# Seven groups of TensorE transposes in the head of a decoder layer done by DMA transposes

## What was changed

Seven groups of eight transposes leave TensorE: q and k of tile 4, the mix of tiles 2 and 3, and x1 of tiles 0, 1, 2 and 3. With them go seven copies on ScalarE. Ten DMA transposes are added to SyncE's queue, between the loads of the gate and ple weights and behind them. The order of TensorE, ScalarE and VectorE changes at some places: on ScalarE the casts of the ple weight now stand ahead of the square of tile 3's output (`sq2(3)`), and on TensorE the scores of tile 4 come after its state update and half of tile 1's output projection.

```diff
@@ sync_program
-            for k in range(4):
+            for k in range(3):
                 piece(PI["gate", k])
+            qD(4)
+            kD(4)
+            piece(PI["gate", 3])
+            mixD(2)
+            mixE(2)
             e.wait_ge(sem["mixa"], 4)
-            for k in range(4, 8):
+            for k in range(4, 6):
                 piece(PI["gate", k])
+            mixD(3)
+            mixE(3)
+            for k in range(6, 8):
+                piece(PI["gate", k])
+            x1D(0)
             for k in range(2):
                 piece(PI["ple", k])
+            x1D(1)
             load_xT(5)
             load_rope(5)
             load_p(2)
             load_p(3)
+            x1D(2)
+            x1D(3)
             store_y(0)
@@ tensor_program
             z(4, "su")
-            e.wait_ge(sem["mixa"], 2)
-            qktr(4, PTB[3])
             z(4, "rg")
-            e.wait_ge(sem["mixTa"], 2)
-            mixtr(2)
             e.wait_ge(sem["ot"], 4)
             out_half(0, G[0], 0)
-            e.wait_ge(sem["mixTa"], 3)
-            mixtr(3)
             out_half(0, G[1], 1)
+            e.wait_ge(sem["mixa"], 3)
+            state(4)
+            out_half(1, G[2], 0)
             e.wait_ge(sem["mixa"], 4)
             scores(4, G[4])
-            state(4)
-            out_half(1, G[2], 0)
             e.wait_ge(sem["S"], 5)
             out_half(1, G[3], 1)
             o(4, G[4])
             e.wait_ge(sem["bt"], 1)
             out_half(2, G[0], 0)
             out_half(2, G[1], 1)
-            x1tr(0)
             z(4, "sg")
             e.wait_ge(sem["bt"], 2)
             out_half(3, G[2], 0)
             out_half(3, G[3], 1)
-            e.wait_ge(sem["x1Ta"], 1)
-            x1tr(1)
             e.wait_ge(sem["bt"], 3)
             gate(0, PAIR_A)
             e.wait_ge(sem["rga"], 5)
             e.wait_ge(sem["sga"], 5)
-            e.wait_ge(sem["x1Ta"], 2)
-            x1tr(2)
             ple(0, PAIR_Z)
             e.wait_ge(sem["bt"], 4)
             gate(1, PAIR_B)
             e.wait_ge(sem["th"], 1)
             ple(1, PAIR_A)
-            e.wait_ge(sem["x1Ta"], 3)
-            x1tr(3)
             e.wait_ge(sem["yg"], 1)
             gate(2, PAIR_Z)
@@ scalar_program
             mixTa(1)
             cast("out", 6)
-            mixTa(2)
             sua(4, zb(4, "su"))
             table(AF.Silu, 3)
-            qkTa(4, PTB[3])
-            mixTa(3)
+            cast("gate", 1)
             sq2(0, PAIR_A)
-            cast("gate", 1)
+            rga(4, zb(4, "rg"))
             cast("gate", 3)
             sq2(1, PAIR_B)
-            rga(4, zb(4, "rg"))
             cast("gate", 5)
             sq2(2, PAIR_A)
+            cast("gate", 7)
             sga(4, zb(4, "sg"))
-            x1Ta(0)
-            cast("gate", 7)
+            cast("ple", 0)
+            cast("ple", 1)
             sq2(3, PAIR_B)
-            cast("ple", 0)
-            x1Ta(1)
-            cast("ple", 1)
             sbf(4)
             th(0, PAIR_A)
-            x1Ta(2)
             th(1, PAIR_B)
-            x1Ta(3)
             th(2, PAIR_Z)
@@ vector_program
             ln(4)
+            S(4)
             sc(4, G[4])
-            S(4)
             vx(4)
```

More of the change, by code:

```diff
@@ L74 @@
         "xt z_q z_k z_v z_sv z_su z_rg z_sg qk sc u o sgu mixtr out x1tr gate ple qp us "
-        "sq tab vb qkTa sva sua rga sga sbf mixTa sq2 x1Ta x1D qkD mixD mixE th castA castP "
+        "sq tab vb qkTa sva sua rga sga sbf mixTa sq2 x1Ta x1D x1D0 x1D1 x1D2 x1D3 qkD qkD4 mixD mixDE2 mixDE3 mixE th castA castP "
         "identb xtD rab bns ln svn vx scd S gns gagg ot bias mixa bt xs x1 yg y castD qm vm usd "
@@ L124, in rot_n @@
     return 8 + 2 * (p - 4) + (b == "k")
-def x1_n(p):
-    return p if p < 4 else 4 + p - (NPOS - 2)
 def mix_n(p):
-    return p if p < 5 else 5 + p - (NPOS - 2)
+    return p if p < 2 else 2 if p == 4 else 3 + p - (NPOS - 2)
 def qk_n(p):
-    return min(p, 5)
+    return min(p, 4)
 def batch(i):
@@ L393, in x1D @@
                 e.wait_ge(sem["x1"], p + 1)
-                e.dma_start_transpose(out=T[p].A, in_=flat(T[p].QK)).then_inc(sem["x1D"], 16)
+                e.dma_start_transpose(out=T[p].A, in_=flat(T[p].QK)).then_inc(sem["x1D%d" % p if p < 4 else "x1D"], 16)
             def qD(p):
@@ L400, in qD @@
                 e.wait_ge(sem["rot"], rot_n(p, "q") + 1)
-                e.dma_start_transpose(out=c.QK[:, 0:4, :], in_=c.QR).then_inc(sem["qkD"], 16)
+                e.dma_start_transpose(out=c.QK[:, 0:4, :], in_=c.QR).then_inc(sem["qkD4" if p == 4 else "qkD"], 16)
             def kD(p):
@@ L406, in kD @@
                 e.wait_ge(sem["rot"], rot_n(p, "k") + 1)
-                e.dma_start_transpose(out=c.QK[:, 4:8, :], in_=c.KR).then_inc(sem["qkD"], 16)
+                e.dma_start_transpose(out=c.QK[:, 4:8, :], in_=c.KR).then_inc(sem["qkD4" if p == 4 else "qkD"], 16)
             def mixD(p):
@@ L412, in mixD @@
                 e.wait_ge(sem["mixb"], p + 1)
-                e.dma_start_transpose(out=c.A[:, 4:8, :], in_=c.KRB).then_inc(sem["mixD"], 16)
+                e.dma_start_transpose(out=c.A[:, 4:8, :], in_=c.KRB).then_inc(sem["mixDE%d" % p if p < 4 else "mixD"], 16)
             def mixE(p):
@@ L418, in mixE @@
                 e.wait_ge(sem["mixa"], p + 1)
-                e.dma_start_transpose(out=c.A[:, 0:4, :], in_=c.VX).then_inc(sem["mixE"], 16)
+                e.dma_start_transpose(out=c.A[:, 0:4, :], in_=c.VX).then_inc(sem["mixDE%d" % p if p < 4 else "mixE"], 16)
             def us_load(b):
@@ L648, in scores @@
                 c = T[p]
-                if 4 < p < LAST:
+                if p == 4:
+                    e.wait_ge(sem["qkD4"], 32)
+                elif 4 < p < LAST:
                     e.wait_ge(sem["qkD"], 32 * (p - 4))
@@ L737, in out_half @@
                 c = T[p]
-                if n == 0:
+                if n == 0 and p in (2, 3):
+                    e.wait_ge(sem["mixDE%d" % p], 32)
+                elif n == 0:
                     e.wait_ge(sem["mixTa"], mix_n(p) + 1)
@@ L764, in out @@
                 out_quarter(p, G[1], 1, range(4), False)
[L766 to L771, removed]
             def gate_half(p, bank, n):
                 c = T[p]
-                if 3 < p < LAST - 1:
+                if p < 4:
+                    e.wait_ge(sem["x1D%d" % p], 16)
+                else:
                     e.wait_ge(sem["x1D"], 16 * (p - 3))
-                else:
-                    e.wait_ge(sem["x1Ta"], x1_n(p) + 1)
                 for k in range(8):
@@ L997, in x1tr_half @@
                 if i == LAST:
-                    e.wait_ge(sem["x1Ta"], 5 + n)
+                    e.wait_ge(sem["x1Ta"], 1 + n)
                 for k in range(4):
@@ L1003, in gate_quarter @@
             def gate_quarter(i, bank, n, kh):
-                e.wait_ge(sem["x1Ta"], (5 if i == u else 7) + kh)
+                e.wait_ge(sem["x1Ta"], (1 if i == u else 3) + kh)
                 for k in range(4 * kh, 4 * kh + 4):
@@ L1057, in sq @@
                 e.wait_ge(d_x[c.s], 16 * (c.use + 1))
-                if 4 < p < 8:
-                    e.wait_ge(sem["x1tr"], p - 3)
-                elif p > 7:
+                if 4 < p < 9:
+                    e.wait_ge(sem["x1D%d" % (p - 5)], 16)
+                elif p > 8:
                     e.wait_ge(sem["x1D"], 16 * (p - 7))
@@ L1142, in sq2 @@
                 e.activation(out=flat(c.A), in_=pair, func=AF.Square, accum_out=c.ssq2).then_inc(sem["sq2"], 1)
-            def x1Ta(p):
-                e.wait_ge(sem["x1tr"], x1_n(p) + 1)
-                e.activation(out=T[p].A, in_=PTv, func=AF.Copy).then_inc(sem["x1Ta"], 1)
             def th(p, pair):
@@ L1286, in x1Ta_half @@
             def x1Ta_half(i, n):
-                e.wait_ge(sem["x1tr"], (5 if i == u else 7) + n)
+                e.wait_ge(sem["x1tr"], (1 if i == u else 3) + n)
                 e.activation(out=T[i].A[:, 4 * n:4 * n + 4, :], in_=XTv[n], func=AF.Copy).then_inc(sem["x1Ta"], 1)
```

## The computation

```python
h = rms_norm(x, norm_pre)
z = h @ w_in                      # 1024 -> 3584: su sv sg rq rk rv rg
a_out, v_rows = spatial_gating(gelu(su), gelu(sv), sgu_w, sgu_b, sgu_ln)
a_out = silu(sg) * a_out
q = rotary(rq, pos); k = rotary(rk, pos) * RET_DK ** -0.5
o, s_final = retention(q, k, rv, s0)          # 4 heads of 128
b_out = silu(rg) * group_norm(o)
mix = concatenate([a_out, b_out]) @ w_out     # 1024 -> 1024
x = x + rms_norm(mix, norm_post)              # called x1 below
x = x + sigmoid(x @ w_ple_gate) * (p @ w_ple_proj)
```

## Baseline

| | |
|---|---|
| time, median of 3 | 405.07 us |
| the profiled execution | 404.14 us |
| its span (slowest core) | 402.5 us |
| TensorE busy | 384.3 us, 95% |
| VectorE busy | 296.2 us, 74% |
| ScalarE busy | 229.6 us, 57% |
| GpSimd busy | 218.4 us, 54% |
| share of TensorE on the chain that ended last | 79% |
| DMA queue of SyncE, share of 16 engines | 64.8% |

### Its profile

The page is one execution under the profiler, slowest core; times in us unless marked ns, Lnnn a source line. Parts: engine busy times, 40 slices in busy tenths (PEclk is TensorE's granted clock), DMA queues, the critical chain, the costliest instruction groups (busy, mean ns, idle before and its releaser), DMA issues.

```text
span 402.5 us, 8188 instructions; the slowest of 8 cores (399.3 to 402.5 us)
## 1 busy us (share of the span) xinstructions
PE 384.3 (95%) x2280; PEld 187.4 (47%) x2280; DVE 296.2 (74%) x644; ACT 229.6 (57%) x383; POOL 218.4 (54%) x314
## 2 busy tenths in 40 slices
PE   4799999999999999999989989999999999999994
PEld 4444455555544444444434434444444444445442
DVE  3446859968887686868676876878796969778766
ACT  4456559787834846565554634565554655663542
POOL 1345778995395374766655271736446361818320
PEclk9699999999999999999999999999999999999999
DMA  7999989998449854568595598878776875720202
GB/s 191 321 328 290 329 267 279 304 294 255 121 130 216 263 131 129 116 158 146 153 158 145 103 163 220 204 196 199 184 227 145 191 180 112 204 68 5 77 0 106
DMA packets 65227, 73.51 MB, mean 183 GB/s; under 512 B 38048, under 2 KB 45216, under 8 KB 65184
## 3 DMA queue, kind: packets, MB, share of 16 engines
q1 hardware_dynamic: 62880, 70.90, 64.8%
q0 software_dynamic: 2304, 2.10, 4.5%
HBM read 52.92 MB, written 13.63 MB: 165 GB/s over the span
## 4 chain that ended last, share of the span: by engine, by line
PE 79%; DVE 6%; DMA 5%; issue 4%; ACT 2%; POOL 2%; SPq 0%; POOLq 0%; DVEq 0%; ACTq 0%
PE ps_z L634 31%; PE ps_g L782 11%; PE ps_g L749 10%; PE ps_g L604 6%; PE ps_z L604 5%; PE ps_g L743 4%; DMA s_x<-x 2%; PE ps_g L798 2%; PE ps_t L604 2%; DMA s_xt<-s_qk 1%; DMA s_xt<-s_kr 1%; PE ps_g L722 1%; DVE s_ba L1465 1%; PE ps_g L654 1%; DVE s_x L1468 1%
## 5 line engine op out<-in xcount | busy, mean ns | idle before, releaser
L634 PE MATMUL ps_z<-s_win,s_xt 128*128 128x512 bf16 x672 | 153.1, 379 | 0.0
L634 PEld LDWEIGHTS ps_z<-s_win,s_xt 128*128 128x128 bf16 x672 | 64.0, 98 | 71.4
L782 PE MATMUL ps_g<-s_wgate,s_xt 128*128 128x512 bf16 x208 | 48.6, 379 | 1.2 <-DMA s_xt<-s_qk 1.2
L1738 POOL TENSOR_TENSOR s_stat<-s_stat 128x4 f32<-128x4 f32 x17 | 5.3, 312 | 64.7 <-DVE s_stat L1428 64.7
L749 PE MATMUL ps_g<-s_wout,s_xt 128*128 128x512 bf16 x160 | 36.3, 379 | 1.8 <-DMA s_xt<-s_kr 1.8
L1156 ACT ACTIVATE s_ba<-ps_g 128x1024 f32<-128x1024 f32 x14 | 14.3, 1024 | 39.9 <-PE ps_g L782 39.9
L1131 ACT ACT_TABLE_LOAD x27 | 34.6, 1283 | 0.5
L782 PEld LDWEIGHTS ps_g<-s_wgate,s_xt 128*128 128x128 bf16 x208 | 19.5, 98 | 23.6 <-issue 2.2
L1475 DVE SCALAR_TENSOR_TENSOR s_ba<-s_ba,ps_g 128x1024 f32<-128x1024 f32 x15 | 18.3, 1220 | 15.4 <-ACT s_ba L1156 15.4
L1724 POOL TENSOR_TENSOR s_vh<-s_vb,s_cf 128x512 bf16<-128x512 bf16 x15 | 22.9, 1529 | 11.5 <-ACT s_vb L1087 11.5
L1142 ACT ACTIVATE s_xt<-ps_g 128x1024 bf16<-128x1024 f32 x14 | 14.3, 1024 | 23.9 <-PE ps_g L749 20.9
(11 more groups left out here) (242 smaller groups left out, 760.1 us busy)
## 6 DMA issues: line engine op xcount, KB each, us to landing
s_x<-x SPq DMA_DIRECT2D x16, 512.0 KB, 5.1
yp<-s_x SPq DMA_DIRECT2D x14, 512.0 KB, 3.9
s_stage<-w_in SPq DMA_DIRECT2D x13, 512.0 KB, 13.2
s_xst<-xT SPq DMA_DIRECT2D x13, 512.0 KB, 6.4
s_ba<-w_in SPq DMA_DIRECT2D x6, 512.0 KB, 13.0
s_wgate<-w_in SPq DMA_DIRECT2D x6, 512.0 KB, 12.8
s_stage<-st SPq DMA_DIRECT2D x10, 256.0 KB, 4.5
ss_out<-s_stage SPq DMA_DIRECT2D x10, 256.0 KB, 5.3
```

The costliest lines, as they stand in the source:

```text
L634: m = e.matmul(out=Z[n % 2], lhsT=T[p].A[:, k, :], rhs=win[:, k, nb * 512:(nb + 1) * 512], start=(k == 0), stop=(k == 7))
L782: m = e.matmul(out=bank, lhsT=c.A[:, k, :], rhs=wgate[:, k, n * 512:(n + 1) * 512], start=(k == 0), stop=(k == 7))
```

## Measured

Run time went up by 1.5%.

| | before | after |
|---|---|---|
| time, median of 6 | 405.06 us | 410.29 us |
| lowest and highest of the 6 | 403.69 to 405.74 | 408.05 to 412.83 |
| ratio, 95% interval | | 1.015 (1.0125 to 1.0175) |
| the profiled execution | 404.14 us | 412.83 us |
| its spans, all cores | 399.3 to 402.5 us | 400.6 to 411.3 us |

A forecast was written before the change was run, and what follows sets the result against it. TensorE was taken to bound the kernel where the change acts; of at most 3.15 us removed, a middle gain of 1.2 us between 0.4 and 1.9 was kept, giving 403.9 us, range 402.0 to 406.2 us.

The forecast's parts named there:

- seven groups of 0.45 us, 3.15 us in all, leave TensorE: On TensorE: each group of eight transposes holds it 0.45 us; seven go, so at most 3.15 us leave the path.
- Four of the seven groups stood ahead of the end of tile 3's output projection, so that would end 1.8 us earlier: On TensorE: with four groups gone ahead of it, tile 3's output projection was to end 1.8 us earlier.
- The chain from the ple load over its casts and tile 3's square: Late ple load, casts, then tile 3's square: chain was to end at 113.9, tile 2's gate starting about 0.4 us earlier.
- the 1.9 us: Case of ple loads landing 1.5 us sooner, in a less crowded queue: tile 2's gate would start 1.9 us earlier.
- The loop behind is fed by TensorE throughout and should keep that gain: In the loop behind tile 2's gate: the gain of 1.2 us was to last.
- The rival that was named: Ten transfers crowd the queue during gate and ple loads; casts and square 3 us later, about 407 us; slower: chance 0.20.

The follow-up runs named there:

- the ple weight out of the way: The changed kernel with both ple loads issued ahead of the transfer of x1 of tile 0 and their casts behind tile 3's square; 407.33 us, ratio 1.0065.

## Afterwards

### Why the prediction was wrong

The prediction said 403.9 us, 1.2 us faster; the kernel took 410.29 us against 405.06, a ratio of 1.015 (1.0125 to 1.0175).

The main cause is that what TensorE waits for came late: squares on ScalarE, and the scales that GpSimd computes from them, stood in their lists behind casts of weights that had not landed. The change did this in two ways. It put the cast of a gate piece ahead of tile 0's square and both ple casts ahead of tile 3's, and its own transfers made the loads leave later, by 1.8 to 5.2 us on the slowest core. An engine works its list in order, so VectorE, and then TensorE, waited. On the slowest core tile 3's square ran at 109.06 us, 3.5 us after its projection had ended; before, on core 7, it started 0.1 us after. The Trainium skill, PSUM — Partial Sum Buffer, section "Engine vs sequencer instructions", says that the queues of ScalarE, VectorE and GpSimd are strict FIFO; the 3.5 us of this square agree.

How much of the loss the order on ScalarE is, two runs show. With nothing but that order put back, the changed kernel took 407.26 us instead of 410.29; it is 0.8% slower than the kernel before instead of 1.5%, or 3.1 us instead of 5.2 against the medians beside each. So this order is two fifths to half of the loss. With only x1 of tiles 0 to 3 by transfer, and q, k and the mix transposed by TensorE as before, the same edit took 410.17 us to 405.97, 1.4% to 0.4%, over two thirds of that kernel's loss. GpSimd's part was read from the timelines and not tested: with ScalarE's order back, tile 0's gate still waited 0.8 to 1.7 us.

What is left of the whole change's loss with ScalarE's order back arises behind tile 2's gate. Every core came to that gate after 39.45 to 40.82 us from the start of tile 4's q projection, where before it was 41.00 or more. Then the scores of tile 5 waited 0.5 to 3.5 us for the transfer of k on seven cores of eight, and the three cores that waited over 3.2 us were the three slowest of the profile (404.5 to 407.1 us; the others 399.2 to 403.1).

Point by point:

- That seven groups of 0.45 us, 3.15 us in all, leave TensorE was right. They all stood between tile 4's q projection and tile 2's gate. On the slowest core four new waits in that stretch sum to 5.19 us; less 3.15 that is 2.04 us, and the stretch grew by 2.1 to 2.3. With only x1 by transfer and ScalarE's old order, four groups (1.8 us) went and the stretch became shorter on every core, by 0.2 to 1.8 us.
- "Four of the seven groups stood ahead of the end of tile 3's output projection, so that would end 1.8 us earlier" is the step that failed. From the start of tile 4's q projection it ended after 31.49 us on the slowest core, after 31.21 on the same core before. Three of these groups, 1.35 us, stood ahead of tile 2's output projection, which had no slack. On core 7 before, VectorE was done at 94.94 us with what frees its banks, and it started at 95.19; in the changed kernel, where it waits, it starts as close behind VectorE:

```profile
93.66 1.28 DVE L1465 SCALAR_TENSOR_TENSOR s_ba<-ps_g,s_stat,s_gpost 128x1024 f32<-128x1024 f32 x1
95.19 3.61 PE L743 MATMUL ps_g<-s_wout,s_xt 128*128 128x512 bf16 x16 [0.16 <-issue]
```

  So TensorE came early and waited 1.3 to 1.5 us there on all eight cores, and on the slowest core 1.02 us ahead of the scores of tile 4 besides. The sum looked for slack only behind this point. With only q, k and the mix by transfer, so that just these three groups leave TensorE, the wait is 1.3 to 1.5 us as well, and the kernel gained nothing: 405.90 us, 0.45% slower than before. With ScalarE's old order and all ten transfers the wait is still 1.3 to 1.4 us, although VectorE is done 0.7 us earlier than before, counted from the start of tile 4's q projection. With only x1 by transfer none of the three groups is gone, but with the gate cast ahead of tile 0's square VectorE is done 0.95 us later and the wait is 1.1 to 1.3 us; with ScalarE's old order it is gone.
- The chain from the ple load over its casts and tile 3's square, which was to leave tile 2's gate a gain of 0.4 to 1.9 us, was the right mechanism with wrong sizes and its end in the wrong place. The first load was put at 97.7 us and the end of the casts at 105.8; on the slowest core they were 99.84 and 109.2. The landing (5.7 us against 6.1) was not the error. What was left out is that all six transfers among the gate loads stand ahead as well and hold the queue 1.2 us each at least, one of them 4.05 us, and that the x1 which releases the queue is itself late. The wait came at tile 1's gate and not at tile 2's: before, VectorE was done with tile 3's projection 1.4 us ahead of tile 1's gate; after, that gate waited 0.6 to 2.5 us on the eight cores, and tile 2's under 0.5. Nor did an earlier load bring the 1.9 us: with the ple loads in front of the x1 transfers and their casts behind tile 3's square, x1 of tile 0 landed late and its gate waited 2.3 to 3.4 us (407.33 us).
- "The loop behind is fed by TensorE throughout and should keep that gain" failed by the largest single wait of the slowest core, 3.33 us ahead of the scores of tile 5, and 1.8 to 3.3 us on six cores of eight; before it was 0.6 us at most. GpSimd starts seven loads of states 7.1 to 7.3 us ahead of the k transfer of tile 5 on seven cores, where before it was 9.5 to 9.6 us, and there that transfer lands after 6.6 to 10.5 us instead of 5.7 to 7.5. The one core that kept 9.5 us had 6.1 us and no wait. The spacing is not all of it: with only x1 by transfer one core had 9.6 us and still a landing of 9.0. That the loads do it is shown by moving them behind GpSimd's work on tile 5 (414.39 us): k then landed after 2.4 to 2.5 us, the wait went on all eight cores, and the transfer that now followed them took 10.4 us instead of 4.5. The Trainium skill, Trainium Kernel Development and Optimization, section "Key Constraints", says that DMAs issued from the SP, ACT and POOL queues run on the same 16 DMA engines and interleave; this pair of runs agrees.
- Why GpSimd came later against TensorE is read from the timelines, not tested: on the slowest core its product for the mix of tile 4 started 1.2 us ahead of tile 2's gate (2.6 us before, on core 7), and its scaling of tile 5's x took 2.87 us instead of 1.90. The two add to 2.4 us.
- The rival that was named, crowded transfers that bring the casts and the square 3 us late and about 407 us, was the right direction. Slower by over 0.2% had been given a chance of 0.20, and the rival held one wait where there were five. That the gate cast now stood ahead of tile 0's square, and that GpSimd's list holds casts of the same late weights, was in neither.

What stays open is the last 0.4%: with ScalarE's old order and only x1 by transfer the kernel is 1.2 us ahead at tile 2's gate, in the median of the cores, and is still slower at the end, ratio 1.0043 (1.0022 to 1.0063). From there to the scores of tile 5 it gives back 0.9 us, from these to the scores of tile 8 another 1.1, with waits for k of tile 5 and for x1 in the loop, and from there to the end another 1.0 (203.6 against 202.6 us). Together that is the 1.8 us by which it is slower, but what delays the transfers behind tile 5 is not shown. Whether a later start of the states' loads that meets no transfer would turn this into a gain was not tried.

### What to carry to other kernels

An engine's list is part of the dependency chain: an instruction that waits for a transfer delays all that is behind it, so a cast of data that may land late belongs behind the work that others wait for, and moving a load means checking every list that holds a cast of what it brings. When transposes go from TensorE to a queue, count what stands behind them in that queue, and what other engines' loads they will meet, before counting TensorE's saving. Look for the slack at each wait of the stretch and not at one: here the first of them, ahead of tile 2's output projection, had none, so the work taken out in front of it turned into waiting.

### What was not expected of the hardware

- The same transposing transfer inside SBUF, k of tile 5, landed after 2.4 to 2.5 us with GpSimd's seven loads of 128 KB moved behind it and after 6.6 to 10.5 us with them 7.1 to 7.3 us ahead of it; the q transfer just in front of it took up to 11.7 us. When it is issued, and against what, made a factor of four at the same size.
- Issuing such a transfer held SyncE's queue for 1.2 us as a rule, and once in the changed kernel for 4.05 us. The share of busy DMA engines between 86 and 92 us, around that one, was 1.37 as the profile counts it, against 0.85 in the same window of that core before; whether that is the cause was not tested.
- Twelve times, in the kernels with only x1 by transfer and with the ple weight out of the way, TensorE waited 2.2 to 3.4 us ahead of a gate. Eight of these gates then took 5.1 to 5.3 us instead of 3.6, the other four 3.61. With the loads of states moved later, one gate behind 1.97 us took 5.30 and one behind 1.81 us took 3.61. So the length of the wait alone does not decide it. Tile 1's gate on core 7 of after is such a case:

```profile
110.89 5.13 PE L788 MATMUL ps_g<-s_wgate,s_xt 128*128 128x512 bf16 x16 [2.51 <-DVE s_ba L1449]
```

The granted clock from 111 to 114 us is 0.50 there, the level of 1.2 GHz, behind 2.51 us in which TensorE had nothing to do. Where it falls, such a wait costs 1.5 to 1.7 us more than its own length (5.08 to 5.30 us for the 16 matmuls against 3.61).
